# Parallel attention and convolution layer on eight cores: input pieces in two stages, the LayerNorm epilogue, z units and gates in another order

## The diff under test

Five things. (1) An own input piece is split into three functions: the weighting into `hTo` (`own_half`), the square into a buffer of its own `xsq` (`own_sq`), and the sums (`own_sum`), the last one piece behind; the other tokens' pieces are split alike, the sums one unit behind. The spread of the factors stands ahead of the first GLU product, and pieces of the third group stand among the GLU evacuations. (2) The first convolution stands after three GLU units of chunk 2, the later ones after the second unit of their chunk, where all stood after the first. (3) `ln_epi` and the reciprocal of `stats` move from the z_attn units to the K and Q products, whose buffers move to another place and have one `csb` in place of two. (4) The 16 z_conv units stand 2, 2, 2 and 10 in the four quarters, where they stood 4 in each; the panels' order follows. (5) The first gate products and one of the output products stand ahead of the transposes of the last two heads.

```diff
...
-        KQB = 43136
-        csb = [f32v(r1, KQB + 4096 * k, 1024).rearrange("p (a n) -> p a n", a=2) for k in range(2)]
-        crs = f32v(r1, KQB + 8192, 1024).rearrange("p (a n) -> p a n", a=2)
-        rp = [f32v(r1, KQB + 12288 + 4096 * k, 1024).rearrange("p (a n) -> p a n", a=2) for k in range(2)]
-        kst = [bfv(r1, KQB + 20480 + 1024 * k, 512) for k in range(4)]
+        csb = f32v(r1, 20992, 1024).rearrange("p (a n) -> p a n", a=2)
+        crs = f32v(r1, 8704, 1024).rearrange("p (a n) -> p a n", a=2)
+        rp = [f32v(r1, 12800 + 4096 * k, 1024).rearrange("p (a n) -> p a n", a=2) for k in range(2)]
+        kst = [bfv(r1, 1024 * k, 512) for k in range(4)]
...
+        xsq = [f32v(uT_a, 6144 + 6144 * k, 1536).rearrange("p (a n) -> p a n", a=4) for k in range(2)]
...
-        def x_piece(xv, nm, q, n, dst, hn, sv, sn):
+        def x_half(xv, nm, q, n, dst, hn):
             if q % 2 == 0:
...
                          reads=[nm, 'cf'], writes=[hn])
-            t.op('act', lambda e: e.activation(out=xv, in_=xv, func=AF.Square), reads=[nm], writes=[nm])
+        def x_sum(xv, nm, q, sv, sn):
             t.op('dve', lambda e: e.tensor_tensor(out=xv[:, 0:2, :], in0=xv[:, 0:2, :], in1=xv[:, 2:4, :], op=ALU.add), reads=[nm], writes=[nm])
...
-        def own_piece(idx):
+        def own_half(idx):
             g, q = divmod(idx, 4)
-            x_piece(xs[idx % 8], ('xs', idx % 8), q, 384, hTo[:, 4 * q:4 * q + 4, 384 * g:384 * g + 384], ('hTo', g, q),
-                    So[:, 384 * g:384 * g + 384], ('So', g))
-        def oth_piece(idx):
+            x_half(xs[idx % 8], ('xs', idx % 8), q, 384, hTo[:, 4 * q:4 * q + 4, 384 * g:384 * g + 384], ('hTo', g, q))
+        def own_sq(idx):
+            t.op('act', lambda e: e.activation(out=xsq[idx % 2], in_=xs[idx % 8], func=AF.Square), reads=[('xs', idx % 8)], writes=[('xsq', idx % 2)])
+        def own_sum(idx):
+            g, q = divmod(idx, 4)
+            x_sum(xsq[idx % 2], ('xsq', idx % 2), q, So[:, 384 * g:384 * g + 384], ('So', g))
+        def oth_half(idx):
             k, q = divmod(idx, 4)
-            x_piece(xso[idx % 3], ('xso', idx % 3), q, 256, hTx[:, 4 * q:4 * q + 4, 256 * k:256 * k + 256], ('hTx', k, q),
-                    Sx[:, 256 * k:256 * k + 256], ('Sx', k))
+            xv, nm = xso[idx % 3], ('xso', idx % 3)
+            x_half(xv, nm, q, 256, hTx[:, 4 * q:4 * q + 4, 256 * k:256 * k + 256], ('hTx', k, q))
+            t.op('act', lambda e: e.activation(out=xv, in_=xv, func=AF.Square), reads=[nm], writes=[nm])
+        def oth_sum(idx):
+            k, q = divmod(idx, 4)
+            x_sum(xso[idx % 3], ('xso', idx % 3), q, Sx[:, 256 * k:256 * k + 256], ('Sx', k))
...
-        def spread(col, nm, i, b, off):
+        def diag(col, nm, i):
             t.op('dve', lambda e: e.tensor_scalar(out=dg[i % 3], in0=ident, scalar1=col, scalar2=1024.0, op0=ALU.mult, op1=ALU.mult),
                  reads=['cb', nm], writes=[('dg', i % 3)])
+        def spread(i, b, off):
             t.op('pe', lambda e: e.matmul(bank(b, 128, off), lhsT=onesf, rhs=dg[i % 3], start=True, stop=True),
...
             sum_cols([So[:, 384 * g + 128 * i:384 * g + 128 * i + 128] for i in range(3)], [('So', g)])
-        def own_factors(g):
             rsqrt(rgrp[:, g, :], bank(6, 3), 3, 1024.0 / D, 1e-6, [('ps', 6)], [('rgrp', g)])
             for i in range(3):
-                spread(rgrp[:, g, i:i + 1], ('rgrp', g), i, 7, 128 * i)
+                diag(rgrp[:, g, i:i + 1], ('rgrp', g), i)
+        def own_factors(g):
+            for i in range(3):
+                spread(i, 7, 128 * i)
             t.op('act', lambda e: e.activation(out=R1[:, 384 * g:384 * g + 384], in_=bank(7, 384), func=AF.Copy), reads=[('ps', 7)], writes=[('R1', g)])
...
+        def stats_end():
+            vn = [('s2', 0), ('s2', 1)]
             t.op('dve', lambda e: e.reciprocal(out=s2, in_=s2), reads=vn, writes=vn)
...
+        wait_most('sp', 1)
+        def own_run(i, last):
+            own_half(i)
+            own_sq(i)
+            if i % 4:
+                own_sum(i - 1)
+            if last:
+                own_sum(i)
         for i in range(4):
-            own_piece(i)
-            if i == 1:
-                wait_most('sp', 1)
-            if i >= 1:
-                x_load(7 + i)
-        x_load(11)
-        own_sums(0)
-        glu_mm(0, 0)
-        own_factors(0)
-        glu_ev(0, 0)
+            own_run(i, i == 3)
+            x_load(8 + i)
         wait_for('pool', [('xs', 2)])
...
         t.dma('sp', cfs[:, CF_A:CF_N], cf_d[:, CF_A:CF_N], writes=['cfB'], key='cfB')
+        own_sums(0)
+        own_factors(0)
+        glu_mm(0, 0)
         for i in range(4, 8):
-            own_piece(i)
+            own_run(i, i == 7)
+            if i == 5:
+                glu_ev(0, 0)
         t.handover([('xs', 6), ('xs', 7)], [('xso', k) for k in range(3)] + [('Sx', k) for k in range(4)])
+        wait_most('sp', 2)
         for i in range(3):
...
         own_factors(1)
+        own_run(8, False)
         glu_ev(0, 1)
+        own_run(9, False)
+        glu_mm(1, 1)
         glu_ev(1, 0)
-        for i in range(8, 12):
-            own_piece(i)
+        own_run(10, False)
+        glu_ev(1, 1)
+        own_run(11, True)
         t.handover([('xs', k) for k in range(6)], [('s1', 0), ('s1', 1), ('s2', 0), ('s2', 1)] + [('yT', cc, th) for cc in range(8) for th in range(2)])
-        glu(1, 1)
+        t.handover([('xsq', k) for k in range(2)], [('uT', cc, g) for cc in range(2, 8) for g in range(3)])
         glu_mm(0, 2)
...
         glu_ev(1, 2)
-        own_cols()
-        t.handover([('So', g) for g in range(3)], ['ysq', ('zat', 0)])
         nx = 0
...
                 glu_mm(cc, g)
-                if g == 0:
+                if g == (2 if cc == 2 else 1):
                     conv(cc - 2)
...
                 glu_ev(cc, g)
+                if cc == 2 and g == 0:
+                    own_cols()
+                    t.handover([('So', k) for k in range(3)], ['ysq', ('zat', 0)])
+                if 0 < nx <= 16:
+                    oth_sum(nx - 1)
+                    if nx + 2 < 16:
+                        xt_load(nx + 2)
                 if nx < 16:
-                    oth_piece(nx)
-                    if nx + 3 < 16:
-                        xt_load(nx + 3)
-                    nx += 1
+                    oth_half(nx)
+                nx += 1
...
-        stats()
-        for u in range(4):
-            za_unit(1, u, zb)
-        for g in (2, 3):
+        for g in range(1, 4):
             for u in range(4):
-                ln_epi(4 * (g - 2) + u)
                 za_unit(g, u, zb)
...
-        t.handover(lnbuf, kqbuf)
+        kqbuf = ['csb', 'crs', ('rp', 0), ('rp', 1)] + [('kst', k) for k in range(4)]
+        t.handover(phase1 + [('ta', 0), ('ta', 1)], kqbuf)
+        cs_load(0)
+        stats()
         kb = Banks(list(range(8)))
-        cs_load(0)
-        cs_load(1)
         for tg in range(4):
             cs_scale(tg)
-            if tg + 2 < 4:
-                cs_load(tg + 2)
+            if tg + 1 < 4:
+                cs_load(tg + 1)
             kq_rope(P_K0, False, tg, kb)
+            if tg == 0:
+                stats_end()
             if tg < 2:
                 kq_rope(P_Q0, True, tg, kb)
-        for jp in range(1, 4):
-            for ci in range(2):
-                for tg in range(4):
-                    kq_plain(P_K + jp - 1, False, jp, ci, tg, kb)
-        for jp in range(1, 4):
-            for ci in range(2):
-                for tg in range(2):
-                    kq_plain(P_Q + jp - 1, True, jp, ci, tg, kb)
+        plain = [(False, jp, ci, tg) for jp in range(1, 4) for ci in range(2) for tg in range(4)] \
+            + [(True, jp, ci, tg) for jp in range(1, 4) for ci in range(2) for tg in range(2)]
+        for n, (isq, jp, ci, tg) in enumerate(plain):
+            kq_plain((P_Q if isq else P_K) + jp - 1, isq, jp, ci, tg, kb)
+            if n % 4 == 1 and n // 4 < 8:
+                ln_epi(n // 4)
...
             fill = []
+            zcu = [(cc, tg) for cc in ((0,), (1,), (2,), (3, 4, 5, 6, 7))[g] for tg in range(2)]
+            if g == 1:
+                for cc, tg in zcu:
+                    fill += zc_pieces(cc, tg, fb)
             if g < 3:
...
                 t.handover(oth_res, [('ozT', h) for h in range(8)] + [('wop', 0), ('wop', 1)])
-            for k in range(4):
-                fill += zc_pieces(2 * g + k // 2, k % 2, fb)
-                if g == 3:
-                    fill += [oz_turn(h, fb) for h in ((0,), (1, 2), (3,), (4, 5))[k]]
+            if g != 1:
+                for k, (cc, tg) in enumerate(zcu):
+                    fill += zc_pieces(cc, tg, fb)
+                    if g == 3 and k >= 4:
+                        fill.append(oz_turn(k - 4, fb))
...
-        for h in (6, 7):
-            oz_turn(h, Banks([6 + h % 2]))()
```

(64 more changed lines are left out.)

## The program it belongs to

```python
h = rms_norm(x, norm_pre_w)                         # x: (4, 2048, 2048) f32
q, k, v, z_a, u_glu, z_c, ga, gc = split(h @ w_in)  # 1024 x4 | 2048 | 1024 | 2048 | 2048
# branch A: 8 heads, two softmax maps each, causal
q, k = partial_rotary(q), partial_rotary(k)
o = softmax(q1 k1') v - lam * softmax(q2 k2') v
o = rms_norm(o, subln_w) * (1 - lam_init) * silu(z_a)
y_attn = o @ w_o_attn
# branch B
u = causal_depthwise_conv(glu(u_glu + b_glu), w_dw) + b_dw      # width 31
u = silu(layer_norm(u)) * silu(z_c)
y_conv = u @ w_pw2 + b_pw2
# merge
m = sigmoid(ga) * y_attn + sigmoid(gc) * y_conv
out = x + rms_norm(m @ w_out, norm_post_w)
```

## Where the time went without the edit

| what | value |
|---|---|
| time, median of 3 runs | 1324.44 us (lowest 1323.44) |
| the profiled execution: its time, its span | 1321.43 us, 1319.8 us (cores 1313.9 to 1319.8) |
| PE busy | 1179.5 us, 89% |
| DVE, ACT, POOL busy | 580.3 us (44%), 377.6 us (29%), 102.1 us (8%) |
| chain that ended last | PE 74%, DVE 11%, ACT 6%, issue 6%, DMA 2% |

### Profiler output for the unedited kernel

How to read it: one execution, slowest core, us unless ns; L and a number is a source line. 1 busy time by engine, 2 the same in 40 slices (tenths; PEclk the granted TensorE clock), 3 DMA queues, 4 the chain that set the end, 5 groups by cost and what they waited for, 6 DMA issues and landing times.

```text
span 1319.8 us, 21482 instructions; the slowest of 8 cores (1313.9 to 1319.8 us)
## 1 busy us (share of the span) xinstructions
PE 1179.5 (89%) x7856; PEld 648.4 (49%) x7900; DVE 580.3 (44%) x1270; ACT 377.6 (29%) x495; POOL 102.1 (8%) x196
## 2 busy tenths in 40 slices
PE   0566998999699999999999988689999999999996
PEld 0233554668244446775756644434444444444442
DVE  3453566645652121346466466533333333331443
ACT  3330444443200001455545556511111111110111
POOL 0101100101010011000000000001110111000000
PEclk9677999989799999999999999889999999999998
DMA  7816787634336356215123151246337865536643
GB/s 195 203 46 118 168 192 176 135 69 65 96 69 119 72 100 136 34 28 83 29 33 58 34 88 26 33 65 91 47 63 121 125 84 91 95 54 159 184 136 127
DMA packets 51365, 126.85 MB, mean 96 GB/s; under 512 B 5824, under 2 KB 12096, under 8 KB 48064
## 3 DMA queue, kind: packets, MB, share of 16 engines
q0 software_dynamic: 27648, 62.93, 32.3%
q1 hardware_dynamic: 23328, 62.44, 16.1%
q10 hardware_dynamic: 288, 0.11, 0.0%
HBM read 171.33 MB, written 17.04 MB: 143 GB/s over the span
## 4 chain that ended last, share of the span: by engine, by line
PE 74%; DVE 11%; ACT 6%; issue 6%; DMA 2%; DVEq 0%; ACTq 0%; SPq 0%
PE ps L1077 17%; PE ps L660 13%; PE ps L628 11%; PE ps L1124 8%; PE ps L499 5%; PE ps L1085 4%; PE ps L777 4%; PE ps L1081 4%; PE ps L748 3%; PE ps L865 3%; PE ps L545 1%; ACT hTo L431 1%; DVE zoz L821 1%; ACT zoz L433 1%; DVE hTo L427 1%
## 5 line engine op out<-in xcount | busy, mean ns | idle before, releaser
L1077 PE MATMUL ps<-hTo,wring 128*128 128x512 bf16 x1024 | 228.8, 382 | 0.0
L499 PE MATMUL ps<-hTo,wring 128*128 128x384 bf16 x768 | 143.3, 350 | 34.3 <-DVE hTo L427 13.9
L172 POOL DMA_DIRECT2D wring<-wp x176 | 93.4, 548 | 1008.2 <-PE ps L748 307.4
L1077 PEld LDWEIGHTS ps<-hTo,wring 128*128 128x128 bf16 x1024 | 100.8, 98 | 122.5 <-issue 3.5
L758 ACT ACTIVATE r<-ps 128x1024 bf16<-128x1024 f32 (+1 forms) x128 | 122.9, 968 | 105.2 <-PE ps L748 96.2
L499 PEld LDWEIGHTS ps<-hTo,wring 128*128 128x128 bf16 x768 | 78.1, 104 | 98.4 <-issue 57.2
L660 PE MATMUL ps<-hTo,wring 128*128 128x512 bf16 x512 | 114.1, 384 | 12.5 <-ACT r L641 12.5
L1092 ACT ACTIVATE zoz<-zoz 128x512 f32<-128x512 f32 x64 | 40.3, 629 | 283.6 <-DVE zoz L1090 283.6
L777 PE MATMUL ps<-r 128*128 128x129 bf16 x1216 | 102.0, 222 | 21.5 <-DVE small L801 8.1
L628 PE MATMUL ps<-wring,hTo 128*128 128x256 bf16 x1024 | 120.1, 273 | 0.9 <-PE ps L748 0.9
L1090 DVE TENSOR_TENSOR zoz<-ps,zoz 128x512 f32<-128x512 f32 x64 | 44.2, 691 | 150.1 <-PE ps L1077 150.1
(11 more groups left out here) (129 smaller groups left out, 1097.9 us busy)
## 6 DMA issues: line engine op xcount, KB each, us to landing
wring<-wp POOLq DMA_DIRECT2D x176, 256.0 KB, 8.5
r<-usc SPq DMA_DIRECT2D x32, 287.2 KB, 5.8
zoz<-xt SPq DMA_DIRECT2D x16, 512.0 KB, 5.7
hTx<-wop POOLq DMA_DIRECT2D x8, 1024.0 KB, 18.9
hTo<-xr SPq DMA_DIRECT2D x8, 1024.0 KB, 7.6
out<-hTo SPq DMA_DIRECT2D x16, 512.0 KB, 2.9
r<-xo SPq DMA_DIRECT2D x10, 768.0 KB, 11.3
ks<-r SPq DMA_DIRECT2D x32, 128.0 KB, 2.3
```

The lines of the kernel that those rows point to most:

```text
L172: eng.dma_start(out=it[1][0], in_=it[1][1]).then_inc(self.dsem[it[2]], 16)
L499: t.op('pe', lambda e, dc=dc, x=x: e.matmul(bank(2 * par + x, 384), lhsT=w[:, dc, 128 * x:128 * x + 128], rhs=hTo[:, dc, 384 * g:384 * g + ...
L1077: t.op('pe', lambda e, dc=dc, k=k, w=w, o=o, cs=cs, tg=tg: e.matmul(o[k], lhsT=w[:, dc, cs], rhs=rhs512(dc, tg), start=(dc == 0), stop=(dc ...
```

## Measured

Change in run time: -4.9%.

The time went from 1324.15 us to 1259.29 us (medians), a ratio of 0.9514 with a 95% interval of 0.9496 to 0.9533. The profiled execution of after took 1258.71 us, its slowest core 1256.9 us.

What follows compares the result with a forecast made beforehand. TensorE was taken to set the end of nearly every stage; savings of 19 + 7 + 10 + 5 + 12 + 7 + 3 = 63 us gave about 1261 us, 8 times in 10 between 1243 and 1287.

Steps and rivals of the forecast that it cites:

- Pieces and their clock: Input and first GLU units: pipelining saves about 19 of 24 us of TensorE waits; fuller TensorE regains about 7 us of clock.
- The reason given for the waits that stay: Input and first GLU units: about 19 of 24 us go; the rest stays because the last pieces still have to land.
- The other reason: Input and first GLU units: part of the 24 us stays because the factors now stand ahead of the first product.
- The convolution's wait: First convolution: its 12.0 us wait for the shifted load shrinks to about 2, as two more GLU units cover it.
- Late evacuations: GLU stage: half of the 10.3 us that TensorE lost to late GLU evacuations is saved, 5 us.
- The epilogue: Beside the K products: the 12.5 us wait is DVE's backlog, and the K stage has room for it; 12 us.
- The gates: Gates ahead of the transposes: the 7.2 us wait is covered by 40 products; 7 us.
- The z units: Attention's last quarter: six more units fill TensorE's holes, but other quarters lose that filling and DVE is busy; 3 us net.

## Afterwards

### Why the prediction was right

The main cause of the 65 us is that TensorE no longer waits for work that passed back and forth between VectorE and ScalarE ahead of it. With the own pieces alone squared in place and summed at once, the end of the GLU stage came 17.3 us later; with the other tokens' sums alone put back to their place, 10.3 us later. Together that is 27.6 of the 64.3 us by which the median core became faster. Moving the LayerNorm epilogue beside the K products gave 15.0 us, the gates ahead of the last transposes 8.9 us, the z units in the last quarter 7.5 us and the convolution's place 2.7 us, each measured by putting it back (the epilogue and the gates in one kernel, read from their two stages). By the estimate from the granted clock, some 14 us of the 64.3 are the clock's and lie within these shifts. The shift for the convolution is the least certain of them: the same stretch moved by up to 1.6 us in kernels that left it alone.

The forecast of 1261 us met 1259.29 us, but that it came so near is luck: the pieces and the convolution brought some 14 us less than their terms, the other four some 15 us more.

- Pieces and their clock, 26 us forecast (19 of waits, 7 of clock). The first product of chunk 2 came 21.0 us earlier (107.27 to 86.23 us), of which 1.8 us are sixteen column sums that now stand behind it, so 19 us are the gain. TensorE's busy time for the same products fell from 49.3 us (51.12 less those 1.84) to 45.29 us, which is the clock's part: 4.0 us, not 7. The rest, 15 us, are waits. The estimate took the 26 parts in a hundred missing from a window's mean clock as lost by its products; but that mean counts idle time too, and a good part of the window's products ran at full length (32 of them in 5.36 us, as after the change).
- The reason given for the waits that stay, that the last pieces have to land, fell. ScalarE's weighting of the last piece began at 69.18 us, behind a sigmoid of the GLU evacuation for which ScalarE had idled 4.1 us; it waited for no load, and TensorE waited 5.2 us for it. The other reason, the factors ahead of the first product, costs nothing either: with them put behind it, that product started at 24.9 instead of 30.9 us, and the GLU stage ended only 0.2 us earlier, because the next group's pieces were not ready.
- The convolution's wait, 10 us forecast, measured 2.7 us. The step that failed is that two more GLU units cover the wait. They cover the first one (12.0 to 0.4 us), but the second and the seventh convolution then waited 4.3 and 3.0 us for their copies, which with all convolutions back at the first unit was none and 1.7 us. The cover counts from the convolution before, behind which the copy is asked for: moved two units and then only one, the second convolution lost a unit of cover, and the seventh likewise. The DMA share of this stage is 0.86 (0.75 before); whether the fuller queues delay these copies as well was not isolated.
- Late evacuations, 5 us forecast as half of the 10.3 us that TensorE waited for them. With the other tokens' sums put back at once the stage took 10.3 us more: 6.6 us of waits for the evacuation, near the forecast, and 2.9 us of longer waits for the convolution's copies, which the forecast did not have. Summing one piece behind takes VectorE's stops of up to 2.7 us out from in front of the evacuation.
- The epilogue, 12 us forecast, measured 15.0 us: the wait of 12.5 us, and 2.4 us in the K stage, where the first 128 products behind the wait ran below full clock (30.07 us before, 27.79 after, first pair of rows below). The forecast called the wait VectorE's backlog; VectorE was not full, but stood 2.42 us of each 5.57 us for ScalarE, which stood 3.41 us for VectorE.
- The gates, 7 us forecast, measured 8.9 us when put back. The wait of 7.2 us was named, but not that the first 32 gate products behind it took 9.64 us and now 7.07 (second pair).
- The z units, 3 us forecast, measured 7.5 us. The step that failed is that the other quarters lose the filling they give up. From the first attention product to the fifth head's last scaling took 217.9 us before and 200.4 after, 17.5 us less, where the products of the six moved units are 20.7 us (96 at 215.8 ns): little was lost there. From that scaling to the last attention product took 95.5 and 106.7 us, only 11.2 us more, and putting the units back restored both.

Before:

```profile
342.11 30.07 PE L660 MATMUL ps<-hTo,wring 128*128 128x512 bf16 x128 [12.52 <-ACT r L641]
...
863.75 9.64 PE L1077 MATMUL ps<-hTo,wring 128*128 128x512 bf16 x32
```

After:

```profile
297.59 27.79 PE L680 MATMUL ps<-hTo,wring 128*128 128x512 bf16 x128
...
800.89 7.07 PE L1116 MATMUL ps<-hTo,wring 128*128 128x512 bf16 x32
```

So the chain and its waits were read rightly from the profile, save for the name of the epilogue's wait; the sizes were right in sum only, 63 us forecast and 65 us measured.

The Trainium skill, in TensorE: Matmul & The Clock Gate, Part 1, says that the array runs at either 1.2 or 2.4 GHz, by how busy it has lately been. The trace agrees in kind: the 50 us window that holds the 12.5 us wait had a granted clock of 0.86, and without that wait the K products ran at 1.00. Here two of the terms above, the epilogue's and the gates', were short by what the clock added to a wait.

### What to carry to other kernels

An engine that runs in program order and stands at an instruction for another engine's result also holds up all that comes behind it; issuing that instruction one unit later added no work here (VectorE was busy 49 us of the first stage either way) and gave 10.3 us in one stage and, with a buffer of its own for the square, 17.3 us in another. A wait that is moved must be followed to the next wait of its kind: of the 12 us that the first convolution no longer waits, about 2.7 came through, because later copies got less cover. Price a long wait of TensorE with the low clock behind it: here 2.3 us beside a wait of 12.5 us and 2.6 us beside one of 7.2 us.

### What the runs showed of the hardware

With the waits gone, the K and Q stage of the profiled execution ran without a hole on all eight cores: 768 products of 512 columns in 165.76 us, 215.8 ns each, at a granted clock of 1.00, the 2.4 GHz level. The Trainium skill, in TensorE: Matmul & The Clock Gate, Part 1, tells the reader to expect 13/16 of that clock in sustained dense products once three cores of a die run them. This stage does not show it, its length being 165.76 us on each core, so for this stretch the measurement decides; on what conditions it depends no run here shows.
